# Ring slot 0 of the split weight tiles placed 64 bytes lower than slots 1 to 3

## The chip, the cores and the metric

The kernel runs on 1 core of a Trainium2 chip. The metric is the device time of one execution in microseconds (us). Three executions of the kernel before took 1452.85, 1454.99 and 1458.46 us; their median, 1454.99 us, is the time that the change is held against.

## The reference, cut to what matters

Two layers of a decoder trunk over 256 tokens of width 1024, all in float32. Each layer is a token mixer (one wide input projection into retention, pooling and RG-LRU branches, three branch projections that are gated and summed, one output projection), then a mixture of 64 experts with top-8 routing and one shared expert.

```python
def token_mixer(x, cos, sin, w_in, gate_b, w_branch, w_out, ...):
    h = x @ w_in                                   # (256, 1024) @ (1024, 6656)
    q, k, v, g, xp, xr, yr, gl = jnp.split(h, cuts, axis=-1)
    ...
    gates = jax.nn.sigmoid(gl.reshape(B, S, N_BRANCH, D) + gate_b)
    merged = gates[:, :, 0] * (branches[0] @ w_branch[0])
    for bi in range(1, N_BRANCH):
        merged = merged + gates[:, :, bi] * (branches[bi] @ w_branch[bi])
    return merged @ w_out

for l in range(DEPTH):
    m = token_mixer(x, ...)
    x = layer_norm(ALPHA * x + m, ln1_g[l], ln1_b[l])
    f = moe_ffn(x, router_w[l], ..., exp_w1[l], exp_w3[l], exp_w2[l], sh_w1[l], sh_w3[l], sh_w2[l])
    x = layer_norm(ALPHA * x + f, ln2_g[l], ln2_b[l])
```

The change touches only the dense products of the token mixer.

## The kernel before

The weights of the mixer's dense products (`w_in`, `w_branch`, `w_out`) pass through the core as 72 pieces per layer. A piece is 128 partitions x 1024 float32 (four blocks of 256 columns, 4 KiB per partition). Piece `a` uses ring slot `a % 4`. Each piece goes through four hands:

- SyncE's queue loads it into `raw[:, s]`.
- ScalarE rounds it to fp32r, `whi` (line 898, called by `hi_part`).
- VectorE or GpSimd forms the rest, `wlo = raw - whi` (line 351, `lo_part`; the first piece of a layer in two halves, line 344).
- TensorE multiplies it three times, in `split3`: line 499 takes the lo half of one operand and the hi half of the other, line 500 the reverse, line 501 hi by hi. The activations are split in the same way beforehand, into `xs_hi`/`xs_lo` and `br_hi`/`br_lo`.

TensorE reads the pieces in three ways. `wide` (a piece is the stationary operand; `xs` or `br` move, 256 columns) serves 60 of 72 pieces with 24 matmuls each, `tall` (`xs` is stationary, the piece moves, 256 columns) the 4 pieces of V with 24 each, and the output projection (`br` is stationary, the piece moves, 512 columns) the last 8 pieces with 12 each. The profile names a matmul `bank<-moving,stationary`, so that `bank<-xs_hi,wlo` is a wide one and `bank<-whi,br_lo` one of the output projection. A load of the stationary operand (PEld) for a matmul runs while the matmul before it streams its moving operand.

Waits are written by hand with semaphores. The order of work on each engine is that of the code, and does not depend on how the tiles are declared.

All tiles lie at addresses chosen by hand, counted in bytes within a partition. `keep` puts one behind another, `at` puts one at a given place, and `skip_to(rest)` moves on to the next address with a given remainder by 256. `X_REST` is the remainder of `xs_hi`, which is 128, and `xs_lo`, `br_hi` and `br_lo` have it too. The four 32 KiB weight slots of the experts, `weights0` to `weights3`, begin at `X_REST + 64`, remainder 192. In the mixer the same memory serves otherwise: slot 2 holds `whi` and `wlo`, 16 KiB each, slot 3 begins with `raw`. So all of `whi`, `wlo` and `raw` has remainder 192 at the start of each slot and of each block of 256 columns.

`tab` begins with the identity matrix, at remainder 128; `m_h`, which line 809 transposes with it, has remainder 0, and `pick_w`, which line 814 transposes, 64. Line 552 multiplies the identity by itself, to keep TensorE busy.

The experts' loop works through 16 groups of four experts per layer, in steps: two up projections (line 789), a down projection (799), the sum back to the tokens (823), transpositions (809, 814) and the gather of the next tokens (771). Its weights come in loads of 2 MB into the four slots. Slots 2 and 3 can be loaded only when the mixer is through with them.

Of the kernel before, what the change touches and what calls it, by code (L numbers as in the profile page):

```python
# [22 lines left out]
F32 = mybir.dt.float32  # L23
R32 = mybir.dt.float32r
I32 = mybir.dt.int32
ALU = mybir.AluOpType
# [3 lines left out]
P = 128  # L30
DEPTH, S, D = 2, 256, 1024
# [5 lines left out]
CW = 256  # L37
PB = 4
RING = 4
# [83 lines left out]
def trunk(nc, x, positions, tables, w_in, gate_b, w_branch, w_out, pool_w, pool_scale, rg_conv_w, rg_conv_b,  # L123
          rg_wa, rg_ba, rg_wx, rg_bx, rg_lambda, ln1_g, ln1_b, router_w, router_bias, exp_w1, exp_w3, exp_w2,
          sh_w1, sh_w3, sh_w2, ln2_g, ln2_b, out):
    with ExitStack() as ctx:

        place = [(nc.sbuf_base + 31) // 32 * 32]

        def at(name, shape, dt, offset):  # L130
            return nc.alloc_sbuf_tensor_at(name, [P] + shape, dt, offset=offset)

        def keep(name, shape, dt=F32):
            t = at(name, shape, dt, place[0])
            place[0] += (int(np.prod(shape)) * 4 + 31) // 32 * 32
            return t
# [10 lines left out]
        rows = keep("rows", [P])  # L147
# [8 lines left out]
        def skip_to(rest):  # L156
            place[0] += (rest - place[0]) % 256

        UNIT = H * S * 4
        slot_at, slots = [], []  # L160
        skip_to(X_REST + 64)
        for i in range(SLOTS):
            slot_at.append(place[0])
            slots.append(keep(f"weights{i}", [2, 2, KD * FE]))

# [23 lines left out]
        def wide_rows(piece):  # L189
            return piece.rearrange("p (a b) c -> p a (b c)", a=2)  # L190

        whi = at("whi", [RING, PB, CW], R32, slot_at[2])
        wlo = at("wlo", [RING, PB, CW], R32, slot_at[2] + RING * PB * CW * 4)

        raw = at("raw", [RING, PB, CW], F32, slot_at[3])
        shw = at("shw", [2, KD, FE], F32, slot_at[3])
# [65 lines left out]
        bank = [ctx.enter_context(nc.psum_tensor(f"bank{i}", [P, 512], F32)) for i in range(8)]  # L262
# [12 lines left out]
        def sig(name, n, credit=0):  # L275
            return Signal(nc, ctx, name, n, credit)
# [6 lines left out]
        hi_done = sig("hi_done", N_PIECES)  # L283
        lo_even, lo_odd = sig("lo_even", N_PIECES // 2, 1), sig("lo_odd", N_PIECES // 2, 1)
        first_half = sig("first_half", 1)
# [54 lines left out]
        def lo_first(eng, vec, l, half):  # L340

            eng.wait_ge(hi_done.sem, hi_done(l, 1))
            k = slice(half * PB // 2, (half + 1) * PB // 2)
            vec.tensor_tensor(wlo[:, 0, k], raw[:, 0, k], whi[:, 0, k].bitcast(F32), ALU.subtract).then_inc(((first_half, lo_even)[half]).sem, 1)

        def lo_part(eng, vec, l, a, n=0, i=0):

            s = a % RING
            eng.wait_ge(hi_done.sem, hi_done(l, a + 1 + n * i))
            which = (lo_even, lo_odd)[a % 2]  # L350
            vec.tensor_tensor(wlo[:, s], raw[:, s], whi[:, s].bitcast(F32), ALU.subtract).then_inc(which.sem, 1)  # L351


        @block.sync
# [141 lines left out]
        def _(pe):  # L496
            def split3(o, a_hi, a_lo, b_hi, b_lo, start, stop):

                nc.tensor.matmul(o, a_lo, b_hi, start=start, stop=False, skip_group_check=True)  # L499
                nc.tensor.matmul(o, a_hi, b_lo, start=False, stop=False, skip_group_check=True)  # L500
                return nc.tensor.matmul(o, a_hi, b_hi, start=False, stop=stop, skip_group_check=True)  # L501
# [4 lines left out]
            def merged_blocks(x):  # L506

                return lambda kk: x[:, (kk // 4 + 1) % 2, kk % 4]

            def wait_piece(l, a, n=0, i=0):  # L510
                which = (lo_even, lo_odd)[a % 2]
                pe.wait_ge(which.sem, which(l, a // 2 + 1 + (n // 2) * i))

            def chunk_rows(l, c, nc_, a, n, i, b_hi, b_lo, to, first, last):

                s = a % RING
                wait_piece(l, a, n, i)
                for m in range(2):
                    for k in range(PB):
                        mm = split3(to[:, m * S:(m + 1) * S], whi[:, s, k, m * P:(m + 1) * P], wlo[:, s, k, m * P:(m + 1) * P],  # L520
                                    b_hi[:, k], b_lo[:, k], first and m == 0 and k == 0, last and k == PB - 1)
                mm.then_inc(used.sem, 1)

# [9 lines left out]
            def tall(l, c, a, lhs_hi, lhs_lo, second=None):  # L533

                pe.wait_ge(evac.sem, evac(l, c - 1))
                for half in range(2):
                    s = (a + half) % RING
                    if half and second:
                        second()
                    wait_piece(l, a + half)  # L540
                    for t in range(T):
                        for k in range(PB):
                            kk = half * PB + k
                            mm = split3(bank[c % 2][:, t * CW:(t + 1) * CW], lhs_hi(kk)[:, t * P:(t + 1) * P],
                                        lhs_lo(kk)[:, t * P:(t + 1) * P], whi[:, s, k], wlo[:, s, k],
                                        half == 0 and t == 0 and k == 0, half == 1 and k == PB - 1)
                    mm.then_inc(used.sem, 1)

# [40 lines left out]
            for l in range(DEPTH):  # L589
# [19 lines left out]
                for j in range(2):  # L609
                    for h in range(H):  # L610
                        mm = nc.tensor.matmul(bank[4 + 2 * j + h // 2][:, (h % 2) * S:(h % 2 + 1) * S], small_w[:, 1 + j, h],
                                              conv[:, h], start=True, stop=True)
                    mm.then_inc(ri_ps.sem, 1)
                tall(l, C_V, P_V, blocks(xs_hi), blocks(xs_lo))

                pe.wait_ge(pool_sum.sem, pool_sum(l, 13))
                for h in range(H):
                    mm = nc.tensor.matmul(bank[2 + h // 2][:, (h % 2) * S:(h % 2 + 1) * S], small_w[:, 0, h], pooled[:, h],
                                          start=True, stop=True)
# [43 lines left out]
                for v in range(4):  # L663
                    gates_chunk(0, v, br_hi[:, 0], br_lo[:, 0], 0)
                    if v == 2:

                        pe.wait_ge(o_unit.sem, o_unit(l, 8))
                        for h in range(H):
                            for t in range(T):
                                mm = nc.tensor.transpose(bank[4 + h // 2][:, (h % 2) * S + t * P:(h % 2) * S + (t + 1) * P], ret[:, t, h * P:(h + 1) * P], ident)  # L670
# [6 lines left out]
                hi, lo = merged_blocks(br_hi), merged_blocks(br_lo)  # L677

                def out_piece(o, j, t):
                    s = (P_OUT + 4 * o + j) % RING  # L680
                    for k in range(2):
                        rows = slice(t * P, (t + 1) * P)
                        mm = split3(bank[o + 2 * t][:, :], hi(2 * j + k)[:, rows], lo(2 * j + k)[:, rows], wide_rows(whi[:, s])[:, k], wide_rows(wlo[:, s])[:, k],
                                    j == 0 and k == 0, j == 3 and k == 1)
                    return mm

# [9 lines left out]
                for j in range(4):  # L696
                    wait_piece(l, P_OUT + 4 + j)
                    mm = out_piece(1, j, 0)
# [23 lines left out]
                for k in range(KD):  # L722

                    if k % 2 == 0:
                        turned = (xt2_dve, xt2_act)[k // 2 % 2]
                        pe.wait_ge(turned.sem, turned(l, k // 4 + 1))
                    mm = nc.tensor.matmul(bank[4][(k % 2) * N_E:(k % 2 + 1) * N_E, 0:S], rw[:, k], xt[:, k], start=k < 2, stop=k >= KD - 2,
                                          skip_group_check=True)
# [4 lines left out]
                for t in range(T):  # L733
                    mm = nc.tensor.transpose(bank[5][:, t * P:(t + 1) * P], sc_t[:, t * P:(t + 1) * P], ident)
# [83 lines left out]
                def add(i, tiles=range(T), parts=(y_lo, y_hi), places=pick_t):  # L818

                    X, half = i // 2, i % 2  # L820
                    for t in tiles:
                        for y in parts:
                            mm = nc.tensor.matmul(bank[2 * t + half][:, :], places[:, X, t * P:(t + 1) * P], y[:, i],  # L823
                                                  start=False, stop=False, skip_group_check=True)
                    return mm
# [62 lines left out]
                for i in range(4):  # L888
                    mm = add(i, (1,), **second)
# [6 lines left out]
        def _(act):  # L896
            def copy_hi(o, i):
                return nc.scalar.activation(o, i, ACT.Copy)  # L898

            def hi_part(l, a, n=0, i=0):  # L900

                s = a % RING
                act.wait_ge(raw_in[s].sem, raw_in[s](l, 16 * (a // RING + 1) + 4 * n * i))
                act.wait_ge(used.sem, used(l, a + 1 - RING + n * i))
                copy_hi(whi[:, s], raw[:, s]).then_inc(hi_done.sem, 1)

            def mix_out(l, c):

# [198 lines left out]
        def _(pool):  # L1107
# [29 lines left out]
            for l in range(DEPTH):  # L1137
                pool.wait_ge(ln.sem, ln(l, 0))
                lo_first(pool, g, l, 1)
                for part in range(4):  # L1140
                    lo_part(pool, g, l, 2 * part + 2)
                    if l == 0:
                        log_series(part)
# [69 lines left out]
        def _(dve):  # L1213
# [109 lines left out]
            dve.reg_mov(fours, 0)  # L1323
            for l in range(DEPTH):
                lo_first(dve, v_, l, 0)
                for kk in range(4):
                    dve.wait_ge(xs_hi_done.sem, xs_hi_done(l, kk + 1))
# [366 lines left out]
```

## Time and profile before

| | us |
|---|---|
| median of 3 executions | 1454.99 |
| profiled execution | 1457.52 |
| its span | 1455.7 |
| TensorE busy | 1435.5 |
| the mixers' dense products, first to last | 12.7 to 230.2, 734.7 to 950.7 |
| one step of the experts, 1037.87 to 1066.99 | 29.12 |

The span runs from the first to the last instruction of the profiled execution, which took 1.8 us more than that. A busy engine is one that has an instruction in it. A matmul's row gives its start and the modelled time to its end, and these overlap for neighbours, so the pace of TensorE is read from the distance between two starts. TensorE's granted clock is full (9 of 9 tenths, the mean 1.00) throughout.

### The profile page before, as it was taken

To read this page: it belongs to the slowest core of one execution; us is meant where nothing else is said; L and a number is where in the kernel's file an instruction comes from. 1 tells how busy PE (TensorE), PEld (TensorE's weight loads), DVE (VectorE), ACT (ScalarE), POOL (GpSimd) and SP (SyncE) were. 2 spreads that over 40 slices of the span, in tenths; PEclk is the share of its full clock that TensorE was granted. 3 is DMA by queue.
4 is the path that set the end of the run, shared out by engine and by line. 5 is a ranking of instruction groups with operands and counts; after the bars stand their busy time and mean duration, and the time that the engine had idled before them with its cause. 6 is when DMAs were issued, how large, how long until landed. Compare 5 with 4: busy or idle time off the path is not lost.

```text
span 1455.7 us, 22437 instructions
## 1 busy us (share of the span) xinstructions
PE 1435.5 (99%) x8733; PEld 934.5 (64%) x8733; DVE 590.2 (41%) x961; ACT 424.5 (29%) x628; POOL 269.3 (19%) x196
## 2 busy tenths in 40 slices
PE   8999999999999999999999999999999999999997
PEld 8999998445544554455499999974554455445543
DVE  4977347222232223222349764462223222322234
ACT  4375443111211121112254744431121112111211
POOL 5754442000000000000055543410000000000000
PEclk9999999999999999999999999999999999999999
DMA  8576765899999999999776767678999999999994
GB/s 277 182 253 213 243 230 218 340 422 420 421 422 422 422 422 422 421 421 422 274 239 213 246 191 257 201 278 340 420 422 422 422 422 422 422 422 422 420 421 172
DMA packets 131632, 496.54 MB, mean 341 GB/s; under 512 B 6129, under 2 KB 74986, under 8 KB 81898
## 3 DMA queue, kind: packets, MB, share of 16 engines
q1 hardware_dynamic: 131544, 495.60, 86.7%
q8 instruction: 44, 0.72, 0.2%
q14 instruction: 26, 0.21, 0.0%
q10 hardware_dynamic: 18, 0.01, 0.0%
HBM read 494.53 MB, written 1.05 MB: 340 GB/s over the span
## 4 chain that ended last, share of the span: by engine, by line
PE 89%; DVE 5%; ACT 3%; issue 1%; DMA 1%; POOL 1%; SPq 0%; DVEq 0%; ACTq 0%; POOLq 0%
PE bank L789 30%; PE bank L799 15%; PE bank L823 8%; PE bank L771 8%; PE bank L499 7%; PE bank L501 7%; PE bank L500 7%; DMA raw<-in_w_in_dram 1%; PE bank L755 1%; PE bank L707 1%; PE bank L809 1%; DVE conv L1349 1%; PE bank L814 1%; POOL wlo L351 1%; ACT whi L898 1%
## 5 line engine op out<-in xcount | busy, mean ns | idle before, releaser
L789 PE MATMUL bank<-weights,xg 128*64 128x512 f32 x2048 | 445.0, 592 | 0.0
L789 PEld LDWEIGHTS bank<-weights,xg 128*64 128x64 f32 x2048 | 147.0, 137 | 291.4 <-issue 291.2
L799 PE MATMUL bank<-weights,m_ht 128*64 128x512 f32 x1024 | 227.2, 595 | 0.7 <-ACT m_ht L1061 0.7
L499 PE MATMUL bank<-xs_hi,wlo 128*128 128x256 f32 x768 | 217.2, 283 | 5.6 <-DVE xs_lo L1328 2.5
L501 PE MATMUL bank<-xs_hi,whi 128*128 128x256 f32 x768 | 215.8, 281 | 0.0
L500 PE MATMUL bank<-xs_lo,whi 128*128 128x256 f32 x768 | 215.8, 281 | 0.0
L351 POOL TENSOR_TENSOR wlo<-raw,whi 128x1024 fp32r<-128x1024 f32 x70 | 176.3, 2519 | 188.5 <-ACT whi L898 186.7
L1206 POOL TENSOR_TENSOR pick_w<-pick,weight 128x224 f32<-128x224 f32 x64 | 34.5, 559 | 857.0 <-PE bank L814 833.6
L898 ACT ACTIVATE whi<-raw 128x1024 fp32r<-128x1024 f32 x144 | 150.4, 1060 | 146.1 <-PE bank L501 106.1
L1632 DVE TENSOR_TENSOR m_t<-bank,m_sg 128x256 f32<-128x256 f32 x64 | 27.2, 424 | 356.2 <-ACT m_sg L1057 356.2
L1627 DVE SCALAR_TENSOR_TENSOR y_lo<-bank,slot_gate,y_hi 128x512 fp32r<-128x512 f32 x128 | 96.1, 751 | 165.9 <-ACT y_hi L1065 165.9
L351 DVE TENSOR_TENSOR wlo<-raw,whi 128x1024 fp32r<-128x1024 f32 x72 | 113.0, 1570 | 120.3 <-ACT whi L898 120.0
L799 PEld LDWEIGHTS bank<-weights,m_ht 128*64 128x64 f32 x1024 | 71.2, 137 | 131.4 <-issue 127.5
L499 PEld LDWEIGHTS bank<-xs_hi,wlo 128*128 128x128 f32 x768 | 145.1, 189 | 7.0 <-DVE xs_lo L1328 3.0
L500 PEld LDWEIGHTS bank<-xs_lo,whi 128*128 128x128 f32 x768 | 146.3, 190 | 0.0
L501 PEld LDWEIGHTS bank<-xs_hi,whi 128*128 128x128 f32 x768 | 146.0, 190 | 0.0
L1057 ACT ACTIVATE m_sg<-bank 128x256 f32<-128x256 f32 x64 | 24.5, 384 | 403.8 <-PE bank L789 403.8
L1065 ACT ACTIVATE y_hi<-bank,slot_gate 128x512 fp32r<-128x512 f32 x128 | 87.9, 687 | 144.8 <-PE bank L799 144.8
L771 PE MATMUL bank<-pick,xs_lo 128*128 128x224 f32 x512 | 118.4, 278 | 0.9 <-DVE pick L1604 0.9
L771 PE MATMUL bank<-pick,xs_hi 128*128 128x224 f32 x512 | 115.9, 276 | 0.0
L823 PE MATMUL bank<-y_lo,pick_t 128*128 128x512 f32 x256 | 104.6, 409 | 0.0
L823 PE MATMUL bank<-y_hi,pick_t 128*128 128x512 f32 x256 | 101.7, 397 | 0.0
(245 smaller groups left out, 1625.1 us busy)
## 6 DMA issues: line engine op xcount, KB each, us to landing
weights<-in_exp_w_dram SPq DMA_DIRECT2D x192, 2048.0 KB, 18.2
raw<-in_w_in_dram SPq DMA_DIRECT2D x104, 512.0 KB, 4.8
raw<-in_w_branch_dram SPq DMA_DIRECT2D x24, 512.0 KB, 4.5
raw<-in_w_out_dram SPq DMA_DIRECT2D x16, 512.0 KB, 4.1
shw<-in_sh_w_dram SPq DMA_DIRECT2D x6, 1024.0 KB, 5.0
lnp<-in_ln_g_dram SPq DMA_DIRECT2D x4, 512.0 KB, 7.4
lnp<-in_ln_b_dram SPq DMA_DIRECT2D x4, 512.0 KB, 8.7
tab<-in_tables_dram SPq DMA_DIRECT2D x2, 766.0 KB, 8.2
```

Source lines behind the costliest of these rows:

```text
L351: vec.tensor_tensor(wlo[:, s], raw[:, s], whi[:, s].bitcast(F32), ALU.subtract).then_inc(which.sem, 1)
L499: nc.tensor.matmul(o, a_lo, b_hi, start=start, stop=False, skip_group_check=True)
L500: nc.tensor.matmul(o, a_hi, b_lo, start=False, stop=False, skip_group_check=True)
L501: return nc.tensor.matmul(o, a_hi, b_hi, start=False, stop=stop, skip_group_check=True)
L771: mm = nc.tensor.matmul(o, lhs, pick[:, t].rearrange("p e c -> p (e c)"), start=t == 0 and part == 0, stop=t == 1 and part == 1)
L789: mm = nc.tensor.matmul(bank[UP_BANK[X]][64 * e:64 * e + 64, :], xg[:, k, 2 * X + e], slots[n % SLOTS][:, :, e, k * FE:(k + 1) * FE], star ...
L799: mm = nc.tensor.matmul(bank[Y_BANK[i]][64 * e:64 * e + 64, :], m_ht[:, X, j, 64 * e:64 * e + 64], slots[n % SLOTS][:, X, e, j * D + half ...
L823: mm = nc.tensor.matmul(bank[2 * t + half][:, :], places[:, X, t * P:(t + 1) * P], y[:, i], start=False, stop=False, skip_group_check=True)
L898: return nc.scalar.activation(o, i, ACT.Copy)
L1065: nc.scalar.activation(y[:, i], bank[Y_BANK[i]][:, :], ACT.Copy, scale=slot_gate[:, i // 2:i // 2 + 1]).then_inc(y_hi_done, 1)
L1206: ins = g.tensor_tensor(pick_w[:, t, :, 0:CAP], pick[:, t].bitcast(F32), gate[:, t, n % NQ].unsqueeze(2).to_broadcast([P, QUAD, CAP]), ALU ...
L1627: v_.scalar_tensor_tensor(rest[:, i], bank[Y_BANK[i]][:, :], slot_gate[:, i // 2:i // 2 + 1], hi[:, i].bitcast(F32), ALU.mult, ALU.subtrac ...
```

## The change

Slot 0 of `whi` and of `wlo` lies 64 bytes lower than before with respect to the other slots, so its remainder is 128, that of `xs` and `br`. To make room for it, 256 bytes are left free ahead of expert slots 2 and 3 each, and `wlo` begins 256 bytes further behind `whi`. Everything that lies behind is moved by 256 or 512 bytes and keeps its remainder. `raw` is one tile as before. `whi` and `wlo` are now lists of four tiles, whose names the uses take by slot. No instruction is added, removed or moved.

```diff
         for i in range(SLOTS):
+            if i >= 2:
+                place[0] += 256
             slot_at.append(place[0])
             slots.append(keep(f"weights{i}", [2, 2, KD * FE]))
...
-        whi = at("whi", [RING, PB, CW], R32, slot_at[2])
-        wlo = at("wlo", [RING, PB, CW], R32, slot_at[2] + RING * PB * CW * 4)
+        LOW = RING * PB * CW * 4 + 256
+        whi = [at(f"whi{s}", [PB, CW], R32, slot_at[2] + s * PB * CW * 4 - (64 if s == 0 else 0)) for s in range(RING)]
+        wlo = [at(f"wlo{s}", [PB, CW], R32, slot_at[2] + LOW + s * PB * CW * 4 - (64 if s == 0 else 0)) for s in range(RING)]
...
-            vec.tensor_tensor(wlo[:, s], raw[:, s], whi[:, s].bitcast(F32), ALU.subtract).then_inc(which.sem, 1)
+            vec.tensor_tensor(wlo[s][:], raw[:, s], whi[s][:].bitcast(F32), ALU.subtract).then_inc(which.sem, 1)
...
-                        mm = split3(to[:, m * S:(m + 1) * S], whi[:, s, k, m * P:(m + 1) * P], wlo[:, s, k, m * P:(m + 1) * P],
+                        mm = split3(to[:, m * S:(m + 1) * S], whi[s][:, k, m * P:(m + 1) * P], wlo[s][:, k, m * P:(m + 1) * P],
                                     b_hi[:, k], b_lo[:, k], first and m == 0 and k == 0, last and k == PB - 1)
...
-                copy_hi(whi[:, s], raw[:, s]).then_inc(hi_done.sem, 1)
+                copy_hi(whi[s][:], raw[:, s]).then_inc(hi_done.sem, 1)
```

## Rows read from the trace of the kernel before

**Rows 1.** The page, engines' busy time: us, share of the span, instructions.
```profile
PE 1435.5 (99%) x8733; PEld 934.5 (64%) x8733; DVE 590.2 (41%) x961; ACT 424.5 (29%) x628; POOL 269.3 (19%) x196
```
**Rows 2.** Stretches: from:to, us, busy us of PE, PEld, DVE, ACT, POOL, clock, DMA, GB/s.
```profile
142.50:218.90 76.40, 76.40 (x604) 74.32 (x603) 30.44 (x35) 36.53 (x47) 33.27 (x14) 1.00 0.71 234
317.35:346.46 29.11, 29.11 (x154) 14.30 (x152) 8.14 (x14) 5.20 (x9) 1.08 (x2) 1.00 1.01 421
1037.87:1066.99 29.12, 29.12 (x155) 14.29 (x152) 8.14 (x14) 5.20 (x9) 1.08 (x2) 1.00 1.01 421
```
**Rows 3.** Waits, the whole span: who waited for whom, us in total, times, longest.
```profile
ACT whi L898 <- PE bank L501: 106.1, 69, 3.0
PE bank L499 <- DVE wlo L351: 1.3, 2, 0.8
PE bank L499 <- POOL wlo L351: 0.9, 2, 0.4
```
**Rows 4.** Timeline of PE, 150 to 160 us: start, us, what.
```profile
149.82 0.28 PE L499 MATMUL bank<-xs_hi,wlo 128*128 128x256 f32 x1
149.94 0.28 PE L500 MATMUL bank<-xs_lo,whi 128*128 128x256 f32 x1
...
159.72 0.28 PE L499 MATMUL bank<-xs_hi,wlo 128*128 128x256 f32 x1
```
**Rows 5.** Timeline of PE, 775 to 781 us.
```profile
774.74 0.28 PE L499 MATMUL bank<-xs_hi,wlo 128*128 128x256 f32 x1
774.86 0.28 PE L500 MATMUL bank<-xs_lo,whi 128*128 128x256 f32 x1
...
780.18 0.28 PE L499 MATMUL bank<-xs_hi,wlo 128*128 128x256 f32 x1
```
**Rows 6.** Timeline of PE around 745.7 us, one transposition between two runs.
```profile
745.50 0.28 PE L500 MATMUL bank<-xs_lo,whi 128*128 128x256 f32 x1
745.62 0.28 PE L501 MATMUL bank<-xs_hi,whi 128*128 128x256 f32 x1
745.73 0.27 PE L598 MATMUL bank<-tab,rows 128*128 128x128 f32 x1
745.76 0.36 PE L499 MATMUL bank<-xs_hi,wlo 128*128 128x256 f32 x1
745.96 0.28 PE L500 MATMUL bank<-xs_lo,whi 128*128 128x256 f32 x1
```
**Rows 7.** Timeline of PE around 772.2 us, a wait between two runs.
```profile
771.16 0.28 PE L501 MATMUL bank<-xs_hi,whi 128*128 128x256 f32 x1
772.24 0.39 PE L499 MATMUL bank<-xs_hi,wlo 128*128 128x256 f32 x1 [0.80 <-DVE wlo L351]
772.46 0.28 PE L500 MATMUL bank<-xs_lo,whi 128*128 128x256 f32 x1
```
**Rows 8.** Groups by line and shape: count, busy us, mean ns of one, idle before.
```profile
L501 PE MATMUL bank<-xs_hi,whi 128*128 128x256 f32 x768 | 215.8, 281 | 0.0
L809 PE MATMUL bank<-tab,m_h 128*128 128x128 f32 x128 | 19.2, 272 | 0.0
L814 PE MATMUL bank<-tab,pick_w 128*128 128x128 f32 x128 | 19.2, 272 | 0.0
L552 PE MATMUL bank<-tab 128*128 128x128 f32 x70 | 8.6, 275 | 0.0
```
**Rows 9.** Timeline of PE, the output projection, layer 1 and then layer 2.
```profile
207.77 0.40 PE L499 MATMUL bank<-whi,br_lo 128*128 128x512 f32 x1
208.47 0.40 PE L499 MATMUL bank<-whi,br_lo 128*128 128x512 f32 x1
...
937.64 0.39 PE L499 MATMUL bank<-whi,br_lo 128*128 128x512 f32 x1
938.33 0.39 PE L499 MATMUL bank<-whi,br_lo 128*128 128x512 f32 x1
```

More of the change, by code:

```diff
@@ L343, in lo_first @@
             k = slice(half * PB // 2, (half + 1) * PB // 2)
-            vec.tensor_tensor(wlo[:, 0, k], raw[:, 0, k], whi[:, 0, k].bitcast(F32), ALU.subtract).then_inc(((first_half, lo_even)[half]).sem, 1)
+            vec.tensor_tensor(wlo[0][:, k], raw[:, 0, k], whi[0][:, k].bitcast(F32), ALU.subtract).then_inc(((first_half, lo_even)[half]).sem, 1)
         def lo_part(eng, vec, l, a, n=0, i=0):
@@ L544, in tall @@
                             mm = split3(bank[c % 2][:, t * CW:(t + 1) * CW], lhs_hi(kk)[:, t * P:(t + 1) * P],
-                                        lhs_lo(kk)[:, t * P:(t + 1) * P], whi[:, s, k], wlo[:, s, k],
+                                        lhs_lo(kk)[:, t * P:(t + 1) * P], whi[s][:, k], wlo[s][:, k],
                                         half == 0 and t == 0 and k == 0, half == 1 and k == PB - 1)
@@ L682, in out_piece @@
                         rows = slice(t * P, (t + 1) * P)
-                        mm = split3(bank[o + 2 * t][:, :], hi(2 * j + k)[:, rows], lo(2 * j + k)[:, rows], wide_rows(whi[:, s])[:, k], wide_rows(wlo[:, s])[:, k],
+                        mm = split3(bank[o + 2 * t][:, :], hi(2 * j + k)[:, rows], lo(2 * j + k)[:, rows], wide_rows(whi[s][:])[:, k], wide_rows(wlo[s][:])[:, k],
                                     j == 0 and k == 0, j == 3 and k == 1)
```

## The prediction

> **What bounds the kernel now.** I read the page first: TensorE is busy for 99% of the span, every other engine for well under half [rows 1]. That a busy engine works at its best pace is not said by this, so the stretches come next. In the mixer, here over 76.4 us of it, PE is busy from end to end, the clock is full and the DMA engines are at 0.71 [rows 2]. In the experts' part PE is also busy throughout, but each step takes 29.12 us with the DMA share at 1.01 [rows 2]: there the loads of weights set the pace, and PE waits inside its rows. The waits tell who is ahead in the mixer: ScalarE waits 106.1 us for TensorE to give a ring slot back, TensorE waits for `wlo` for 1.3 + 0.9 us in all [rows 3]. So the mixer's dense products are paced by TensorE alone, and a nanosecond on each of their matmuls is a nanosecond of the span. The experts' loads into slots 2 and 3 begin when the mixer is through; a mixer that ends earlier moves their whole train forward by as much, a later one backward, and nothing gives it back.
>
> The pace is read from starts in the timeline. From 149.82 to 159.72 there are 84 matmuls of 256 columns, 117.9 ns each [rows 4]. From 774.74 to 780.18 there are 48 of the same kind, with the same operands at the same addresses, 113.3 ns each [rows 5]. TensorE's granted clock is full in both, 2.4 GHz, at which 256 columns stream in 106.7 ns. So every wide matmul pays 11.2 or 6.6 ns on top, and there are two cadences, a long and a short one, 4.5 ns apart. A run keeps its cadence through all four slots until something breaks the run. A single transposition, without a wait, ends a short run and starts a long one: 0.11 to 0.12 us between starts before, 0.20 once, and from there on 117.8 [rows 6]. A wait for `wlo` of 0.80 us ends a long run, and a short one follows [rows 7]. In the timeline I count 16 starts of wide runs, 8 of which settle on the short and 8 on the long one, the first at 16.8 us and the last at 852.3 us. Of the 120 wide pieces of both layers 101 run long, for the two longest runs, from 105.0 and 826.0 us on, are long ones.
>
> **The change part by part.** The instructions and their order are the same on each engine, so only addresses can cost anything.
>
> *The moves by 256 and 512 bytes.* They change no remainder by 256. Nothing in the rows lets me price them; I take nothing, and what an error could come to lies inside the bounds of the next part.
>
> *Slot 0's matmuls.* Its stationary or moving operand has, from now on, the same remainder as the operand at the other side: 128 and 128, where it was 192 and 128. It concerns 15 wide and 1 tall piece of 24 matmuls and 2 of the output projection with 12 in each layer, 2 x (16 x 24 + 2 x 12) = 816 matmuls. No fp32r matmul in this kernel has equal remainders, so the trace does not show the price, and I bound it by plain float32 ones. Transpositions of 128 columns take 272 ns in their row where identity and data differ by 128 or by 64 (lines 809, 814), and 275 ns in line 552, where they are one and the same tile [rows 8]. Equal remainders thus cost about 3 ns in the nearest pair. Downwards: the wide ones stand at 281 ns [rows 8], and if equal remainders rid them of what they pay over the 272 of the transpositions, 9 ns x 816 = 7.3 us come back. Upwards: the output projection takes 0.70 us for three matmuls of 512 columns [rows 9], 233.3 ns each, 20.0 over the 213.3 at which they would stream, which is 8.8 more than a wide one pays; 8.8 x 816 = 7.2 us. At the very far end stands a matmul whose load is not hidden, 0.20 us between two starts instead of 0.118 [rows 6], which would be 82 ns x 816 = 67 us; I leave it out of the range, since equal remainders in the transpositions cost 3 ns and not a load's time. I take 3 ns, as the pair of rows differs in just this: 3 x 816 = +2.4 us.
>
> *The other slots' matmuls.* Their own addresses relate as before. But each passage from slot 3 to slot 0 and from 0 to 1 now changes how the two streams meet, and rows 6 showed that so little as one foreign matmul redraws the cadence. Of the 101 long pieces 75 are in slots 1 to 3, 1800 matmuls; all of them turned short would give 1800 x 4.5 = 8.1 us, none 0. Runs that begin anew came out short 8 times in 16, so I take half: -4.0 us.
>
> The output projection has two cadences as well, 0.70 us for three in layer 1 and 0.69 in layer 2 [rows 9]; over its 96 matmuls per layer that is worth 0.3 us, and I leave it at nothing.
>
> *What else reads or writes the tiles.* ScalarE's rounding and the two engines that form `wlo` now write slot 0 at a remainder of 128 from a `raw` at 192. Where that made them slower, the cover is ScalarE's wait for TensorE, 106.1 us over 69 pieces, 1.5 us each [rows 3]; if it were gone, TensorE would wait at line 499. I take nothing.
>
> Sum: +2.4 - 4.0 = -1.6 us. The profiled execution took 1457.5 us and would take 1455.9 so. The three runs before have their median at 1455.0, 2.5 us lower, and against that the forecast is 1453.4 us.
>
> **The rivals.**
>
> 1. *All short.* Entering slot 0 and leaving it always lands on the short cadence, and slot 0 itself runs short. For it: two cadences at equal addresses are there to be switched between, and one switch without a wait is in the trace [rows 6]. Against it: that one switch went the wrong way, and equal remainders cost something in [rows 8]. It would give 8.1 us from slots 1 to 3 and 26 x 24 x 4.5 = 2.8 us from slot 0's 26 long wide pieces, 1455.0 - 10.9 = 1444.1 us; with slot 0 at its 2.4 us dearer instead, 1449.3.
>
> 2. *Nothing happens.* The two cadences have their cause elsewhere, and neither remainder nor passage matters: 1455.0 us. Against it speak the 275 ns beside the 272. The Trainium skill (SBUF — State Buffer, Who interferes with whom) would have it so: TensorE has separate read ports for the moving operand and for the load of weights, and only the port pair of VectorE and GpSimd causes contention. By that rule the two streams cannot meet whatever their addresses, and the change is worth nothing; the trace does not bear it out in full, since the 3 ns of [rows 8] and the 4.5 ns between [rows 4] and [rows 5] fall on TensorE's own operands.
>
> 3. *Slower: equal remainders are dear in fp32r.* The stationary load and the moving stream start in step and collide again and again. For it: an fp32r stream pays more than a float32 one in every row here (11.2 and 20.0 ns on top), so a collision may cost it more than 3 ns too. At 8.8 ns, 7.2 us; and if on leaving slot 0 the 15 pieces of slots 1 to 3 that run short today turn long, 15 x 24 x 4.5 = 1.6 us more, 1463.8 us. It decides from about 9 ns per matmul of slot 0 on, where 816 of them pass half a percent of the time, 7.3 us; with rival 1's gain in the other slots beside it, only from 19 ns on.
>
> **How the numbers follow.** Forecast 0.36, all short 0.28, nothing 0.16, slower 0.20. Half a percent, 7.3 us, is about what a measurement of this kernel can tell from no change. Of rival 1 about nine tenths lie beyond it, since a slot 0 that stays dear would leave it at 5.7 us (0.25); of rival 3, nine tenths too (0.18). What is left, 0.57, lies within half a percent. The range has to hold eight in ten: it goes down to 1444, where all is short, and up to 1463, where the upper bound of slot 0's price falls, and leaves out the ends beyond. The forecast's own range is narrower, 1449 to 1459, from 3 ns less or more on slot 0's matmuls and from no or all of the half of 8.1 us.
>
> **What the changed kernel's profile would show.** Starts in slot 0's 24 matmuls should lie some 3 ns further apart than the 117.9 of before, about 121; that is the first step, and a distance of 113 or of 127 and more would bring the first or the third rival. The 72 matmuls behind them should lie at 113.3 after some passages and at 117.9 after others; one cadence throughout would mean that a passage without a wait redraws nothing, or always the same way. The experts' step should stay at 29.12 us and TensorE's waits for `wlo` at 2 us or so. I would be wrong above all if slot 0 costs tens of nanoseconds per matmul, which the far bound allows, or if the moved 256 bytes matter in a way that no row here shows.

## The result and the profile after

The changed kernel takes 1458.55 us (median of 21 runs) against 1456.16 us for the kernel before beside it. The ratio is 1.0019, with a 95% interval of 1.0013 to 1.0026: slower by some 2.8 us (1.9 to 3.8), where the two medians lie 2.4 us apart. The forecast was 1.6 us the other way: 1458.55 us lies inside its range of 1444 to 1463, and the direction was wrong.

On the page of the kernel after, the busy time answers to [rows 1]. TensorE has 3.3 us more of it and ScalarE 0.5. VectorE has 3.2 us more too, but not where it writes slot 0: forming `wlo` takes it 1551 ns after 1570. The time lies in two other lines (`conv` 954 ns after 741, `qk` 1404 after 1054).

```profile
PE 1438.8 (99%) x8733; PEld 937.0 (64%) x8733; DVE 593.4 (41%) x961; ACT 425.0 (29%) x628; POOL 270.3 (19%) x196
```

The stretches of the kernel after answer to [rows 2] (columns as there). The experts' step is the 29.12 us of before at a DMA share of 1.01; what the mixer loses is passed on and not made up.

```profile
142.50:218.90 76.40, 76.40 (x604) 74.49 (x603) 30.50 (x35) 36.55 (x47) 33.26 (x14) 1.00 0.69 234
1037.87:1066.99 29.12, 29.12 (x154) 14.29 (x152) 8.14 (x14) 5.21 (x10) 1.08 (x2) 1.00 1.01 421
```

The loss is found in the timeline of PE, where these rows of the kernel after each show the first matmul of a piece: slot 0 at 151.37, then slots 1, 2, 3 (line 502 is line 499 of before; start, us, what).

```profile
151.37 0.28 PE L502 MATMUL bank<-xs_hi,wlo 128*128 128x256 f32 x1
...
154.25 0.28 PE L502 MATMUL bank<-br_hi,wlo 128*128 x1
...
157.07 0.28 PE L502 MATMUL bank<-xs_hi,wlo 128*128 128x256 f32 x1
...
159.90 0.28 PE L502 MATMUL bank<-xs_hi,wlo 128*128 128x256 f32 x1
```

Slot 0's 24 matmuls take 2.88 us, 120.0 ns each, and those of slots 1 and 2 take 2.82 and 2.83 us, the 117.8 ns of the long cadence in [rows 4]. So it goes in all 30 wide pieces of slot 0: none of them is short. And all 26 wide pieces of slot 1 that follow slot 0 without a stop run long. A piece is counted as long or short here, and everywhere below, by the distance between its starts from the fifth matmul on, in the one profiled execution of its kernel; slot 1 has 28 long pieces in all and 2 short ones behind stops. The short cadence of [rows 5] is still there, but only where a run began anew in one of the slots 1 to 3, and no longer than to the next slot 0. The timeline around one such place (the brackets give the wait ahead of a row, and its releaser):

```profile
772.78 0.38 PE L502 MATMUL bank<-xs_hi,wlo 128*128 128x256 f32 x1 [0.69 <-DVE wlo L354]
...
775.62 0.28 PE L502 MATMUL bank<-xs_hi,wlo 128*128 128x256 f32 x1
...
778.34 0.28 PE L502 MATMUL bank<-xs_hi,wlo 128*128 128x256 f32 x1
...
781.51 0.38 PE L502 MATMUL bank<-xs_hi,wlo 128*128 128x256 f32 x1 [0.29 <-DVE tmp L1376]
...
784.48 0.28 PE L502 MATMUL bank<-xs_hi,wlo 128*128 128x256 f32 x1
...
787.30 0.28 PE L502 MATMUL bank<-xs_hi,wlo 128*128 128x256 f32 x1
```

From 775.62 to 778.34, in slot 2, 24 matmuls take 2.72 us, 113.3 ns each. At 781.51 slot 0 begins, at 784.48 slot 1, whose 24 take 2.82 us: long again.

Added up over the 120 wide pieces: in slot 0, 26 that were not short cost 2.2 ns per matmul more (1.4 us) and 4 that were short 6.7 (0.6 us). In slots 1 to 3 there are 11 short ones for 15 (0.4 us). The tall pieces of slot 0 cost 0.1 us more, and the output projections come off 0.3 us better. That is 2.2 us. From the first matmul of the pieces to the last, layer 1's mixer takes 218.2 us after 217.5, layer 2's 217.6 after 216.0, 2.3 us in all. The experts' part between the mixers has 504.5 us in both kernels.

The two sums agree in part by luck. In the profiled execution of before, TensorE's granted clock was not full throughout, as the front part has it: from 14.02 to 17.44 us it was at half, 1.2 GHz. Ahead of the first of these rows TensorE had waited 2.53 us.

```profile
12.68 0.37 PE L499 MATMUL bank<-xs_hi,wlo 128*128 128x256 f32 x1 [2.53 <-DVE xs_lo L1328]
...
14.22 0.41 PE L499 MATMUL bank<-xs_hi,wlo 128*128 128x256 f32 x1
...
16.78 0.41 PE L499 MATMUL bank<-xs_hi,wlo 128*128 128x256 f32 x1
```

The same stretch by windows (us, busy us of PE, clock, DMA, GB/s):

```profile
14.22:16.78 2.56, 2.56 (x13) 0.50 0.76 219
```

The 12 distances from 14.22 to 16.78 are 213.3 ns each. That stretch cost the kernel before some 1.5 us which the kernel after did not pay, and stops of TensorE, layer 1's for the most part, cost the kernel after about as much more. Neither is a price per matmul of slot 0. The layout control below (`e1_same`) has no such stretch in its mixers, and against its 217.1 and 215.8 us the mixers of the kernel after are 2.9 us longer.

TensorE's waits for `wlo` came to 3.3 us, where they were 2.2 [rows 3]:

```profile
PE bank L502 <- POOL wlo L354: 2.1, 4, 0.9
PE bank L502 <- DVE wlo L354: 1.2, 3, 0.7
```

The control has 3.4 us of them, so they do not need slot 0's place to come about.

### The profile page after: what moved, and what is told of

Read it like the earlier page. It is cut to its first block, busy times and chain, and to the rows that moved or that the text cites. A ratio compares the mean times of both kernels' runs of the same rounds, so it can differ in the third digit from the quotient of the medians.

```text
span 1457.4 us, 22437 instructions
## 1 busy us (share of the span) xinstructions
PE 1438.8 (99%) x8733; PEld 937.0 (64%) x8733; DVE 593.4 (41%) x961; ACT 425.0 (29%) x628; POOL 270.3 (19%) x196
## 4 chain that ended last, share of the span: by engine, by line
PE 88%; DVE 5%; ACT 3%; issue 1%; POOL 1%; DMA 1%; SPq 0%; DVEq 0%; ACTq 0%; POOLq 0%
PE bank L792 30%; PE bank L802 15%; PE bank L826 8%; PE bank L774 8%; PE bank L502 7%; PE bank L503 7%; PE bank L504 7%; DVE conv L1352 1%; DMA raw<-in_w_in_dram 1%; PE bank L758 1%; PE bank L710 1%; PE bank L812 1%; PE bank L817 1%; POOL wlo L354 1%; ACT whi L901 1%
## 5 line engine op out<-in xcount | busy, mean ns | idle before, releaser
L502 PE MATMUL bank<-xs_hi,wlo 128*128 128x256 f32 x768 | 217.6, 283 | 4.0 <-POOL wlo L354 2.1
L503 PE MATMUL bank<-xs_lo,whi 128*128 128x256 f32 x768 | 215.8, 281 | 0.0
L354 POOL TENSOR_TENSOR wlo<-raw,whi 128x1024 fp32r<-128x1024 f32 x70 | 177.9, 2542 | 190.0 <-ACT whi L901 188.2
L901 ACT ACTIVATE whi<-raw 128x1024 fp32r<-128x1024 f32 x144 | 150.5, 1060 | 148.0 <-PE bank L504 109.0
L354 DVE TENSOR_TENSOR wlo<-raw,whi 128x1024 fp32r<-128x1024 f32 x72 | 111.6, 1551 | 118.4 <-ACT whi L901 118.1
L774 PE MATMUL bank<-pick,xs_lo 128*128 128x224 f32 x512 | 118.4, 278 | 0.9 <-DVE pick L1607 0.9
```

The costliest lines, as they stand in the source:

```text
L354: vec.tensor_tensor(wlo[s][:], raw[:, s], whi[s][:].bitcast(F32), ALU.subtract).then_inc(which.sem, 1)
L774: mm = nc.tensor.matmul(o, lhs, pick[:, t].rearrange("p e c -> p (e c)"), start=t == 0 and part == 0, stop=t == 1 and part == 1)
```

## The experiments

All but the first two kernels (before, after) use one helper, which puts each slot's tiles at a remainder of its own. `OFF[s]` is how many bytes slot `s` lies above the remainder of `xs` and `br`. In these terms the kernel before has (64, 64, 64, 64), the changed one (0, 64, 64, 64). Each ratio holds a kernel against the kernel before that ran beside it, whose median was 1453.58 us for the first four, 1455.65 us for the next four and 1456.11 us for the last three. A few of its executions took only 1449.6 to 1450.7 us; no trace shows what cadences they had.

```diff
-        LOW = RING * PB * CW * 4 + 256
-        whi = [at(f"whi{s}", ..., slot_at[2] + s * PB * CW * 4 - (64 if s == 0 else 0)) ...]
-        wlo = [at(f"wlo{s}", ..., slot_at[2] + LOW + s * PB * CW * 4 - (64 if s == 0 else 0)) ...]
+        OFF = (64, 64, 64, 64)
+        whi, wlo, spot = [None] * RING, [None] * RING, slot_at[2] - 256
+        for s in sorted(range(RING), key=lambda s: (OFF[s] - 64) % 256):
+            spot += (X_REST + OFF[s] - spot) % 256
+            whi[s] = at(f"whi{s}", [PB, CW], R32, spot)
+            wlo[s] = at(f"wlo{s}", [PB, CW], R32, spot + PB * CW * 4)
+            spot += 2 * PB * CW * 4
```

**The layout alone.** `OFF = (64, 64, 64, 64)`, the diff above.

> The changed layout (256 bytes free ahead of expert slots 2 and 3, four tiles each for whi and wlo, which now alternate in memory) but with all four ring slots at the remainder of before, 64 bytes above that of xs. Theory A (the price hangs on the difference of remainders between the operand that is loaded and the one that streams): the 192 to 256 byte moves cost nothing, wide matmuls start 117.8 or 113.3 ns apart in slot 0 as in the others, ratio to before 1.000 (0.999 to 1.001). Theory B (the moved tiles behind, or the distance of whi and wlo, cost something): the cadence of slot 0 is 117.8 and the time stays near the changed kernel's, ratio 1.002.

Measured: ratio 0.9997 (0.9984 to 1.0009), 1454.21 us. Slot 0 and slot 1 in the timeline of this kernel:

```profile
150.22 0.28 PE L507 MATMUL bank<-xs_hi,wlo 128*128 128x256 f32 x1
...
153.05 0.28 PE L507 MATMUL bank<-br_hi,wlo 128*128 x1
...
155.87 0.28 PE L507 MATMUL bank<-xs_hi,wlo 128*128 128x256 f32 x1
```

2.83 and 2.82 us for 24 matmuls in both slots. Four tiles, the free bytes and the moves by 256 and 512 cost nothing; theory B falls. The count of short pieces is 31 of 120 here, where it was 19 in the profiled execution of before: at equal remainders it differs from one execution to another. Most of that is behind stops, but not all: layer 1's run behind the transposition of line 598, which follows without a stop, is long in the kernel before (from 25.59 us) and short here (from 23.49 us).

**All slots at 0, at 128, at 192.**

```diff
-        OFF = (64, 64, 64, 64)
+        OFF = (0, 0, 0, 0)          # and (128, 128, 128, 128), and (192, 192, 192, 192)
```

> All four slots 64 bytes lower, at the remainder of xs and br. Theory A: every wide matmul starts 120.0 ns after the one before, the short cadence is gone: 101 x 24 x 2.2 + 19 x 24 x 6.7 = 8.4 us more, ratio 1.006. Theory C (slot 0 is dear because it differs from its neighbours, so that two streams meet anew at each passage): with all four alike there is no passage, the cadences are 117.8 and 113.3 and the ratio is 1.000.

> All four slots 128 bytes above the remainder of xs. Theory A: a cadence of its own, somewhere from 109 to 118 ns, since two blocks of 64 bytes lie between the streams; at 113.3 throughout 101 x 24 x 4.5 = 10.9 us less, ratio 0.9925; at 117.8 throughout 2 us more. Theory C: as before, both cadences, ratio 1.000.

> All four slots 192 bytes above the remainder of xs (64 below, by 256). In the kernel before the tall matmuls, in which the roles are exchanged, have just this difference and start 117.8 ns apart. Theory A: wide matmuls start 117.8 ns apart, none 113.3, ratio 1.001 to 1.002, and the tall ones take the difference that wide ones had. Theory C: as before, ratio 1.000.

Measured: all at 0, ratio 1.0058 (1.0038 to 1.0079), 1462.70 us; all at 128, 1.0044 (1.0029 to 1.0059), 1460.23 us; all at 192, 1.0029 (1.0018 to 1.0040), 1457.85 us. The same stretch in the kernel with all at 0, one cadence in all 120 pieces:

```profile
152.77 0.28 PE L507 MATMUL bank<-xs_hi,wlo 128*128 128x256 f32 x1
...
155.65 0.28 PE L507 MATMUL bank<-br_hi,wlo 128*128 x1
...
158.53 0.28 PE L507 MATMUL bank<-xs_hi,wlo 128*128 128x256 f32 x1
```

And with all at 128:

```profile
152.26 0.28 PE L507 MATMUL bank<-xs_hi,wlo 128*128 128x256 f32 x1
...
155.10 0.28 PE L507 MATMUL bank<-br_hi,wlo 128*128 x1
...
157.95 0.28 PE L507 MATMUL bank<-xs_hi,wlo 128*128 128x256 f32 x1
```

The first pair gives 2.88 us for 24, 120.0 ns each; the second 2.84 and 2.85, 118.6 ns, and 29 of that kernel's pieces stand at 120.0. With all at 192 both known cadences occur, 112 pieces at 117.8 and 8 at 113.3, where theory A said none short. These 8 explain little of its ratio: 11 short pieces fewer than in the kernel before are 1.2 us, of the 4.2 measured (2.6 to 5.8), and the rest stays open. Each of these placements has its own cadences, and the forecast of 8.4 us for all at 0 meets the ratio (8.4 of 1454 is 1.0058; the interval allows 5.5 to 11.5 us). Theory C, by which only unlike neighbours cost, falls: there are none here.

**Two good remainders by turns.**

```diff
+        OFF = (64, 192, 64, 192)
```

> Slots 0 and 2 at 64 bytes above xs, slots 1 and 3 at 192. Both remainders kept both cadences when used alone, so theory A sees no price in either; what is tested is the passage without a stop. If a passage keeps a cadence (theory P0), runs stay short or long as they began and the ratio is 1.000 to 1.003. If a passage always lands long (theory P1, what leaving slot 0 did in the changed kernel), every run is at 117.8 from its second piece on: up to 19 x 24 x 4.5 = 2.1 us more, ratio 1.001 to 1.002. If it redraws by chance as my prediction had it (P2), about half of the pieces in the two longest runs are short, ratio 0.996.

Measured: ratio 0.9967 (0.9954 to 0.9980), 1450.43 us, faster than both kernels. The first matmuls of slots 0, 1, 2, 3 and 0 at the start of a long stretch of the timeline:

```profile
104.29 0.36 PE L507 MATMUL bank<-xs_hi,wlo 128*128 128x256 f32 x1
...
107.20 0.28 PE L507 MATMUL bank<-xs_hi,wlo 128*128 128x256 f32 x1
...
110.02 0.28 PE L507 MATMUL bank<-br_hi,wlo 128*128 128x256 f32 x1
...
112.75 0.28 PE L507 MATMUL bank<-xs_hi,wlo 128*128 128x256 f32 x1
...
115.47 0.28 PE L507 MATMUL bank<-xs_hi,wlo 128*128 128x256 f32 x1
```

The run starts long, and slot 1 is long too (2.82 us). The passage from slot 1 (192) to slot 2 (64) makes it short, 2.73 and 2.72 us, and it stays so: 104 of the 120 pieces are short. Neither keeping (P0), nor always long (P1), nor chance (P2) describes it; 0.9967 is near P2's number, by another way. Without a stop, 64 to 192 kept the cadence in all 55 passages. 192 to 64 kept the short one in all 38, and turned a long one short in 6 of 8. The two that it left long stand at the same place in both layers, right after the first piece behind the transpositions of line 670.

**One difference per slot, and half steps of 32 bytes.**

```diff
+        OFF = (0, 192, 128, 64)     # and (64, 96, 64, 32)
```

> One difference per slot: slot 0 at 0, slot 1 at 192, slot 2 at 128, slot 3 at 64. Theory A: each slot's matmuls take the cadence of their own difference whatever the neighbours: 120.0 in slot 0, 117.8 or 113.3 in slot 1, 118.6 or 120.0 in slot 2, 117.8 or 113.3 in slot 3. If the neighbours mattered, cadences between these would show.

> Slots 0 and 2 at 64, slot 1 at 96, slot 3 at 32: is the grain of the effect 64 bytes or finer? If 64-byte blocks count as wholes, 96 behaves as 64 (117.8 or 113.3) and 32 as 0 (120.0). If the distance counts smoothly, 32 lies between 117.8 and 120.0 and 96 between 117.8 and 118.6.

Measured, in one timed execution each, which allows no verdict on their times: 1454.80 and 1456.39 us. The timeline of the first, slots 0, 1, 2, 3, 0:

```profile
150.38 0.28 PE L507 MATMUL bank<-xs_hi,wlo 128*128 128x256 f32 x1
...
153.26 0.28 PE L507 MATMUL bank<-br_hi,wlo 128*128 x1
...
155.98 0.28 PE L507 MATMUL bank<-xs_hi,wlo 128*128 128x256 f32 x1
...
158.82 0.28 PE L507 MATMUL bank<-xs_hi,wlo 128*128 128x256 f32 x1
...
161.56 0.28 PE L507 MATMUL bank<-br_hi,wlo 128*128 x1
```

2.88, 2.72, 2.84 and 2.74 us: 120.0 ns at 0, the short 113.3 at 192, 118.3 at 128, 114.1 at 64. All four are the cadences of the uniform kernels, the last with a short way of settling. Leaving 0 for 192 thus lands short, where leaving 0 for 64 lands long in the changed kernel.

In the second, at the same place, slot 0 (64) takes 2.72 us, slot 1 (96) 2.89, slot 2 (64) 2.72 and slot 3 (32) 2.84:

```profile
151.92 0.28 PE L507 MATMUL bank<-xs_hi,wlo 128*128 128x256 f32 x1
...
154.64 0.28 PE L507 MATMUL bank<-br_hi,wlo 128*128 x1
...
157.53 0.28 PE L507 MATMUL bank<-xs_hi,wlo 128*128 128x256 f32 x1
...
160.25 0.28 PE L507 MATMUL bank<-xs_hi,wlo 128*128 128x256 f32 x1
...
163.09 0.28 PE L507 MATMUL bank<-br_hi,wlo 128*128 x1
```

That is 118.4 ns at 32 and 120.1 at 96. The first holds for all 30 pieces of slot 3, the second for 23 of the 30 of slot 1; the other 7, behind long pieces, stops or transpositions, stood at 117.3 to 118.7. Both readings had it otherwise: 96 is mostly as dear as 0, so whole blocks of 64 do not describe it, and neither does a smooth distance.

**A foreign matmul more.** `OFF = (64, 64, 64, 64)`, and at three places per layer:

```diff
                 nc.tensor.transpose(bank[3][:, 0:P], rows[:], ident).then_inc(rows_ps.sem, 1)
+                warm(1, ident, 6)
...
                 mix_values(3).then_inc(o_ps.sem, 1)
+                warm(1, ident, 4)
...
                         mm.then_inc(o_turned.sem, 1)
+                        warm(1, ident, 6)
```

> All four slots at 64, and one more matmul of 128 columns on a bank nobody uses at that time, at the three places in each layer where a foreign matmul without a stop is followed by a long run (behind line 598's transposition, behind the last mixing of values, behind the transpositions of line 670). It adds 6 x 0.11 = 0.7 us of matmuls. If the cadence of a run is decided by how the two streams stand at its first matmuls, and no more, this changes the starting phase and some of the long runs (88 pieces per execution, 24 x 4.5 ns = 0.11 us each) can turn short: down to 9.5 us less, ratio 0.994. If foreign matmuls always lead to long runs, the ratio is 1.0005.

Measured: ratio 0.9961 (0.9951 to 0.9971), 1449.53 us, with six matmuls more. All six runs concerned, which are long in the kernel before, are short now, and 108 of 120 pieces are. One of them, slot 0 and slot 1 after the added matmul:

```profile
104.32 0.37 PE L507 MATMUL bank<-xs_hi,wlo 128*128 128x256 f32 x1
...
107.14 0.28 PE L507 MATMUL bank<-xs_hi,wlo 128*128 128x256 f32 x1
...
109.86 0.28 PE L507 MATMUL bank<-br_hi,wlo 128*128 128x256 f32 x1
```

The second piece takes 2.72 us. The added matmul shows as two rows of 128 columns. So what stands right ahead of a run has a hand in its cadence. It is not the only one: in the layout control, without the added matmuls, 5 of these 6 runs are long and one came out short by itself.

**Slot 0 elsewhere, and slot 0 at 0 with another neighbour.** These two were made to tell a fixed outcome from chance, and slot 0's own price from what follows it.

```diff
+        OFF = (192, 64, 64, 64)     # and (0, 192, 64, 64)
```

> The change once more, but slot 0 goes 128 bytes up instead of 64 down: slot 0 at 192 above xs, the others at 64. Theory A (slot 0's own price) says 0 for slot 0. Theory S (which cadence a passage without a stop lands on is fixed by the two remainders: 0 to 64 long; 64 to 192, 192 to 64 and 0 to 192 short) says that long runs turn short within a ring's turn: 10.9 us less at most, ratio 0.993 to 0.997. The rival of chance (each passage redraws, half short) would show short and long pieces mixed within a run.

> Slot 0 stays where the change put it, at the remainder of xs, and only slot 1 is moved besides, to 192. Theory S: slot 0 still at 120.0, slots 1 to 3 at 113.3 instead of 117.8 in the two long stretches; slot 0's 2.2 ns x 720 = 1.6 us and 6.7 where it was short against about 8 us from the others: ratio 0.995 to 0.997 to before, where the changed kernel has 1.002. If slot 0's remainder itself spoils the runs behind it, the ratio stays at 1.002.

Measured: 0.9954 (0.9937 to 0.9970), 1449.47 us, and 0.9974 (0.9964 to 0.9984), 1452.51 us. In the first, slots 0, 1, 2 and 3 after a start:

```profile
104.20 0.36 PE L507 MATMUL bank<-xs_hi,wlo 128*128 128x256 f32 x1
...
107.11 0.28 PE L507 MATMUL bank<-xs_hi,wlo 128*128 128x256 f32 x1
...
109.85 0.28 PE L507 MATMUL bank<-br_hi,wlo 128*128 128x256 f32 x1
...
112.57 0.28 PE L507 MATMUL bank<-xs_hi,wlo 128*128 128x256 f32 x1
```

Slot 0 starts long; the first passage, from 192 to 64, turns the run short (2.74, then 2.72 us), and it stays short through the stretch; 108 of 120 pieces are. In the second, slots 0, 1, 2, 3 and 0:

```profile
150.35 0.28 PE L507 MATMUL bank<-xs_hi,wlo 128*128 128x256 f32 x1
...
153.23 0.28 PE L507 MATMUL bank<-br_hi,wlo 128*128 x1
...
155.95 0.28 PE L507 MATMUL bank<-xs_hi,wlo 128*128 128x256 f32 x1
...
158.67 0.28 PE L507 MATMUL bank<-xs_hi,wlo 128*128 128x256 f32 x1
...
161.39 0.28 PE L507 MATMUL bank<-br_hi,wlo 128*128 x1
```

Slot 0 is still at 120.0 ns (2.88 us), but slots 1 to 3 take 2.72 us each. One neighbour moved turns the changed kernel's loss into a gain. The fixed outcome (theory S) holds in both but for one passage: in the first, 192 to 64 left a long run long once, at 92.00 us. The ratio of the second lies a little above the forecast 0.995 to 0.997.

**Both means at once.** `OFF = (64, 192, 64, 192)` with the three added matmuls.

> Slots alternate between 64 and 192, and the three extra matmuls per layer are there as well. Each alone gave 0.996 to 0.997, and each left some long pieces behind stops. If they add up, nearly all wide pieces are short, ratio 0.994 to 0.996; if the one undoes the start of the other, 0.997.

Measured: 0.9963 (0.9949 to 0.9977), 1450.70 us. They don't add up; 104 of 120 pieces are short. Of the 16 that stay long 14 are in runs that began behind a stop, which neither means removes, and 2 begin the run behind line 670's transpositions, which the added matmuls alone had turned. The intervals of this kernel, of the added matmuls and of slot 0 at 192 overlap, and each of these beats both kernels by 0.3% or more.

## Why the prediction was wrong, point by point

*What bounds the kernel: right.* The experts' part took 504.5 to 504.6 us in every kernel here, with mixers of 212 to 220 us around it, and the whole followed the mixers.

*The moves by 256 and 512 bytes at nothing: right*, shown by the layout alone, 0.9997.

*Slot 0's matmuls, 3 x 816 = +2.4 us: right in kind and near in size.* The price is 2.2 ns where the piece was long and 6.7 where it was short, 2.0 us for the wide ones. The pair of plain float32 rows, 275 beside 272 ns, had the size, partly by luck: for these rows a difference of 64 and one of 128 are alike, while the fp32r matmuls take 118.6 or 120.0 ns at 128. All four slots at 0, at 1.0058, agree with the same price four times over.

*The other slots' matmuls, -4.0 us: this step failed.* It measured +0.4 us against the profiled execution of before (11 short pieces in slots 1 to 3 for 15), and +1.4 us against the layout control, which has 24. I took the passages as new throws and half of them as short, from 16 starts of which 8 were short. But those starts stood behind stops and behind foreign matmuls, and a passage within a run is neither. Over all kernels here the passages without a stop went so: 0 to 64 landed long in 26 of 26, 0 to 192 short in 53 of 53, 192 to 64 kept the short cadence in 120 of 120 and turned the long one short in 22 of 27, 128 to 64 landed short in 28 of 28, and 64 to 192 changed nothing in 129. The change contains the one kind among these that lands long. With the two terms as they measured, +2.0 and +0.4, the sum is +2.4 instead of -1.6, and the measured difference is +2.8 (1.9 to 3.8). For the starts behind foreign matmuls chance was at least too simple a word: the six long ones were all short with one matmul more, though one of the six was short in the control as well. Behind stops the outcome does change from one execution to another.

*The output projection at nothing: a small miss.* Its two layers took 22.06 and 22.05 us after 22.41 and 22.00, 0.3 us less.

*What else reads or writes the tiles, at nothing: right.* ScalarE's rounding took 1060 ns in both kernels, `wlo` 1551 ns after 1570 on VectorE and 2542 after 2519 on GpSimd.

*The rivals.* All short did not come true for the changed kernel, though it is what the version with slot 0 at 192 does. Slower came true in its sign, but not by its price: slot 0 cost 2.2 ns in most pieces and 6.7 in 4, not 9. One part of it is what the failed step should have held: pieces that run short today and follow slot 0 turn long. Nothing happens falls: four placements of the same tiles gave 0.9997 to 1.0058. By the Trainium skill (SBUF — State Buffer, Who interferes with whom) TensorE's two read ports are independent and nothing but VectorE's and GpSimd's shared pair causes contention, so those four should be equal; here the measurement differs, and it decides.

*The signs named ahead.* The 120.0 in slot 0 is close to the forecast 121, and "one cadence throughout would mean that a passage without a wait redraws nothing, or always the same way" is what the timeline shows of the passages; for 0 to 64 the experiments say that it is the latter. The waits for `wlo` came to 3.3 us instead of about 2.

*What stays open.* Why 64 and 192 allow two cadences, why 0 and 96 have 120.0, and whether the loaded and the moving operand hinder one another, no run here shows: the remainders decide, but how they do it stays open. Every run moved `whi` and `wlo` alone and left `xs` and `br` at 128, so whether the difference of the two operands counts, or the place of the pieces by itself, was not tested. Why 192 to 64 left a long run long 5 times in 27 is open as well. The tall matmuls stood near 117.8 ns in most placements, and no run tried them alone.

## What to carry to other kernels

Where TensorE is the bound and its matmuls start at a steady distance, look whether that distance has more than one value at equal operands; a few ns per matmul moved this kernel from 0.9954 to 1.0058 of its time. Compare it with a stretch at the lower clock, if the trace has one: half of the distance there is an estimate of what the columns alone take. Price a placement from its steady cadence and from what each passage between placements leads to, one kind of passage at a time: a count over other kinds of start says nothing about it. Before taking an outcome for chance, change what stands ahead of it once and see whether it turns, and look at a second execution of the same kernel.

## What the runs showed of the hardware that was not expected

With the moving operand at remainder 128, the start-to-start distance of fp32r matmuls of 256 columns with a load of 128 columns depends on the remainder by 256 of the loaded one. By how far that lies above the moving operand's, it is 120.0 ns at 0, 118.4 at 32, 113.3 or 117.8 at 64, 120.1 at 96 (117.3 to 118.7 in 7 of 30 pieces), 118.6 or 120.0 at 128, 113.3 or 117.8 at 192, all at the full granted clock. The values at 32 and 96 are from one kernel, in which these slots had neighbours at 64.

At half the clock, in the kernel before and at 64, the distance was 213.3 ns over 12 matmuls. Half of that, 106.7 ns, is what 256 columns would take at the full clock, as an estimate. So the 6.6 or 11.1 ns on top at 64 show at the full clock alone: at half of it nothing is left of them.

The output projection's matmuls of 512 columns have such cadences as well: 22.4 or 22.0 us in the two layers of the kernel before, 21.8 in both with all slots at 0. There the placement that is dear for 256 columns is the cheapest of those tried.
